# A depthwise convolution moved from TensorE to GpSimd in a hybrid RG-LRU and mLSTM block

### What is the reference?

```python
xn = rms_norm(x, g_pre)
proj = xn @ w_in                        # r_x r_z m_x m_z m_o m_i m_f gate_r gate_m
u = causal_dwconv(r_x, rg_conv_w, rg_conv_b)            # 4 taps per channel, and a bias
h_r = rg_lru(u, headwise(u, w_a) + b_a, headwise(u, w_x) + b_x, lam)
y_r = h_r * silu(r_z)
c = silu(causal_dwconv(m_x, ml_conv_w, ml_conv_b))
q, k, v = headwise(c, w_q), headwise(c, w_k) / 16, headwise(m_x, w_v)
h_m = mlstm_chunkwise(q, k, v, i_pre, logf)             # chunks of 128 tokens
h_m = norm(sigmoid(m_o) * h_m) * ml_norm_g + ml_skip * c
y_m = h_m * silu(m_z)
y = sigmoid(gate_r) * (y_r @ w_branch_r) + sigmoid(gate_m) * (y_m @ w_branch_m)
out = x + rms_norm(y @ w_out, g_post)
```

### What was edited?

The RG-LRU convolution is computed by GpSimd in float32: per half one tensor_scalar with the last tap and the bias, and then three times a tensor_scalar and an addition, each waiting for the one before. The diagonal weights, their matmuls and one of ScalarE's two read-outs go; a new step RU casts the result to bf16 on ScalarE. Both RC steps stand ahead of EH. The gate rows (GA, GB) move by one gap, the input rows (X2, X3) too, and in the first head's period the two merge steps of gap 1 move to later gaps. At the start, the first row's inverse root stands ahead of the first weight loads and casts.

```diff
@@ gap_steps
     if h == 3 and t < NT - 1:
-        gaps[0] += [("GA", t + 1, 0, 0)]
+        gaps[1] += [("GA", t + 1, 0, 0)]
...
-        counts = ((2, 2, 2, 2, 2, 0, 0, 0, 1, 1), (2, 1, 1, 2, 1, 0, 0, 0, 0, 1),
+        counts = ((2, 0, 2, 2, 2, 0, 0, 1, 1, 2), (2, 1, 1, 2, 1, 0, 0, 0, 0, 1),
...
         gaps[0] += [("X1", n, 0, a)]
-        gaps[1] += [("X2", n, 0, a)]
-        gaps[3] += [("X3", n, 0, a)]
-        gaps[4] += [("X1", n, 0, b)]
-        gaps[5] += [("X2", n, 0, b)]
-        gaps[7] += [("X3", n, 0, b)]
+        gaps[3] += [("X2", n, 0, a)]
+        gaps[4] += [("X3", n, 0, a), ("X1", n, 0, b)]
+        gaps[6] += [("X2", n, 0, b)]
+        gaps[8] += [("X3", n, 0, b)]
     if h == 3 and t < NT - 1:
         n = t + 1
-        gaps[2] += [("GB", n, 0, 0)]
-        gaps[3] += [("GB", n, 1, 0)]
-        gaps[4] += [("GB", n, 2, 0)]
+        gaps[3] += [("GB", n, 0, 0)]
+        gaps[4] += [("GB", n, 1, 0)]
+        gaps[5] += [("GB", n, 2, 0)]
@@ period
     yield ("RC", t, h, 0)
+    yield ("RC", t, h, 1)
     if prev:
         yield ("EH", *prev, 0)
-    yield ("RC", t, h, 1)
...
     yield ("DM", t, h, 0)
+    yield ("RU", t, h, 0)
     yield ("RG", t, h, 0)
     yield from gaps[2]
+    yield ("RU", t, h, 1)
     yield ("RG", t, h, 1)
@@ tensor_program
-            elif st == "RC":
...
-                for jj in range(4):
-                    inst = mm(b, dgR[:, s, jj, :], rxb[:, s, jj:jj + T], jj == 0, jj == 3)
-                inst.then_inc(pe_ru, 1)
             elif st == "RG":
-                q.wait_ge(a_u, 2 * n + 2)
+                q.wait_ge(a_u, n + 1)
@@ scalar_program
-            elif st == "RC":
-                q.wait_ge(pe_ru, n + 1)
+            elif st == "RU":
+                q.wait_ge(p_u, 7 * n + 7)
                 q.wait_ge(pe_rg, 2 * (n - 1))
-                q.act(ubf[:, s, :], bank(BANK["ru", n]), AF.Identity, bias=pv[:, PV_RCB, c:c + 1]).then_inc(a_u, 1)
-                q.wait_ge(v_b, n - 1)
-                q.act(u32[:, s, :], bank(BANK["ru", n]), AF.Identity, bias=pv[:, PV_RCB, c:c + 1]).then_inc(a_u, 1)
+                q.act(ubf[:, s, :], u32[:, s, :], AF.Copy).then_inc(a_u, 1)
@@ vector_program
-                q.cp(rxb[:, s, 3:3 + T], bank(BANK["rx", n])).then_inc(v_rxb, 1)
+                q.cp(rx32[:, s, 3:3 + T], bank(BANK["rx", n])).then_inc(v_rx, 1)
@@ gpsimd_program
-        q.wait_ge(ld_x[1], 16)
-        for ld in ahead[:4]:
-            first_weights(*ld)
...
                 q.tt(rstd[:, s:s + 1], ms[:, s:s + 1], neghalf[:, 0:1], ALU.pow).then_inc(p_rstd, 1)
+                if k == 0:
+                    q.wait_ge(ld_x[1], 16)
+                if k < 2:
+                    for ld in ahead[2 * k:2 * k + 2]:
+                        first_weights(*ld)
...
+            elif st == "RC":
+                n = 2 * g + s
+                c = 2 * i + s
+                q.wait_ge(v_rx, n + 1)
+                q.wait_ge(p_hiR, n + 1)
+                q.wait_ge(v_b, n - 1)
+                q.wait_ge(a_a, 2 * (n - 2) + 2)
+                q.ts(u32[:, s, :], rx32[:, s, 3:3 + T], pv[:, PV_RCW + 3, c:c + 1], pv[:, PV_RCB, c:c + 1],
+                     ALU.mult, ALU.add).then_inc(p_u, 1)
+                for jj in range(3):
+                    q.wait_ge(p_u, 7 * n + 1 + 2 * jj)
+                    q.ts(tr[:, s, :], rx32[:, s, jj:jj + T], pv[:, PV_RCW + jj, c:c + 1], 0.0,
+                         ALU.mult, ALU.add).then_inc(p_u, 1)
+                    q.wait_ge(p_u, 7 * n + 2 + 2 * jj)
+                    q.tt(u32[:, s, :], u32[:, s, :], tr[:, s, :], ALU.add).then_inc(p_u, 1)
```

More of the change, by code:

```diff
@@ L317, in build @@
     wif = sb("wif", [128, 8, 36], BF16)
-    dgR = sb("dgR", [128, 2, 4, 128], BF16)
     dgM = sb("dgM", [128, 2, 4, 128], BF16)
-    rxb = sb("rxb", [128, 2, 3 + T], BF16)
+    rx32 = sb("rx32", [128, 2, 3 + T])
     mxb = sb("mxb", [128, 2, 3 + T], BF16)
-    hisR = sb("hisR", [128, KC, 3], BF16)
+    hisR = sb("hisR", [128, KC, 3])
     hisM = sb("hisM", [128, KC, 3], BF16)
@@ L404, in build @@
     st_out = [sem("st_out0"), sem("st_out1"), sem("st_out2")]
-    pe_xT, pe_if, pe_gt, pe_rx, pe_ru, pe_rg, pe_rz = [
-        sem(n) for n in ("pe_xT", "pe_if", "pe_gt", "pe_rx", "pe_ru", "pe_rg", "pe_rz")]
+    pe_xT, pe_if, pe_gt, pe_rx, pe_rg, pe_rz = [
+        sem(n) for n in ("pe_xT", "pe_if", "pe_gt", "pe_rx", "pe_rg", "pe_rz")]
     pe_mx, pe_mc, pe_mz, pe_q, pe_qw, pe_kb, pe_vv, pe_mo = [
@@ L416, in build @@
         sem(n) for n in ("a_c", "a_cb", "a_mz", "a_q", "a_v", "a_to", "a_C", "a_hn", "a_tf", "a_ss2")]
-    v_set, v_xnT, v_gst, v_g, v_gx, v_rh, v_wt, v_rxb, v_u, v_b, v_hs, v_hh, v_yr = [
-        sem(n) for n in ("v_set", "v_xnT", "v_gst", "v_g", "v_gx", "v_rh", "v_wt", "v_rxb", "v_u", "v_b",
+    v_set, v_xnT, v_gst, v_g, v_gx, v_rh, v_wt, v_rx, v_u, v_b, v_hs, v_hh, v_yr = [
+        sem(n) for n in ("v_set", "v_xnT", "v_gst", "v_g", "v_gx", "v_rh", "v_wt", "v_rx", "v_u", "v_b",
                          "v_hs", "v_hh", "v_yr")]
@@ L424, in build @@
     v_y1, v_y2, v_yT, v_ob = [sem(n) for n in ("v_y1", "v_y2", "v_yT", "v_ob")]
-    p_set, p_rstd, p_dgR, p_hoR, p_hiR, p_dgM, p_hoM, p_hiM, p_c0, p_h0, p_scm, p_rs, p_ms, p_m2, p_rs2, p_out, p_wif = [
-        sem(n) for n in ("p_set", "p_rstd", "p_dgR", "p_hoR", "p_hiR", "p_dgM", "p_hoM", "p_hiM", "p_c0", "p_h0",
+    p_set, p_rstd, p_u, p_hoR, p_hiR, p_dgM, p_hoM, p_hiM, p_c0, p_h0, p_scm, p_rs, p_ms, p_m2, p_rs2, p_out, p_wif = [
+        sem(n) for n in ("p_set", "p_rstd", "p_u", "p_hoR", "p_hiR", "p_dgM", "p_hoM", "p_hiM", "p_c0", "p_h0",
                          "p_scm", "p_rs", "p_ms", "p_m2", "p_rs2", "p_out", "p_wif")]
@@ L463, in build @@
         elif st == "RX":
-            groups.append((("rx", n), [(v_rxb, n + 1)]))
-        elif st == "RC":
-            groups.append((("ru", n), [(a_u, 2 * n + 2)]))
+            groups.append((("rx", n), [(v_rx, n + 1)]))
         elif st == "RG":
@@ L983, in vector_program @@
                 q.wait_ge(pe_rx, n + 1)
+                q.wait_ge(p_u, 7 * (n - 2) + 7)
                 q.wait_ge(p_hoR, n - 1)
-                q.cp(rxb[:, s, 3:3 + T], bank(BANK["rx", n])).then_inc(v_rxb, 1)
+                q.cp(rx32[:, s, 3:3 + T], bank(BANK["rx", n])).then_inc(v_rx, 1)
             elif st == "QW":
@@ L1054, in vector_program @@
                     q.wait_ge(a_ti, 2 * m + 2)
-                    q.wait_ge(a_u, 2 * m + 2)
+                    q.wait_ge(a_u, m + 1)
                     q.stt(u32[:, p, :], ti[:, p, :], 1.0, u32[:, p, :], ALU.add, ALU.mult).then_inc(v_u, 1)
@@ L1147, in gpsimd_program @@
                 q.tt(rstd[:, s:s + 1], ms[:, s:s + 1], neghalf[:, 0:1], ALU.pow).then_inc(p_rstd, 1)
-                if k == 3:
+                if k == 0:
[3 more added lines that the diff above has]
+                        first_weights(*ld)
+                elif k == 2:
+                    q.wait_ge(p_set, 1)
+                    q.wait_ge(ld_wif, 16)
+                    q.cp(wif[:, :, 0:4], wif32[:, :, 0:4]).then_inc(p_wif, 1)
+                    q.cp(wif[:, :, 32:36], wif32[:, :, 4:8]).then_inc(p_wif, 1)
+                elif k == 3:
                     small = ((wqT, wqkv_d[0]), (wkT, wqkv_d[1]), (wv[:], wqkv_d[2]), (wa[:], wgate_d[0]),
                              (wx[:], wgate_d[1]))
[L1152 to L1155, removed]
+                    for dst, src in small:
+                        q.dma(dst[:, 0:2], src[:, 0:2]).then_inc(ld_head0, 16)
+                    for ld in ahead[4:10]:
                         first_weights(*ld)
@@ L1158, in gpsimd_program @@
                         q.dma(dst[:, 2:8], src[:, 2:8], max_dma_last_dim=4096).then_inc(ld_heads, 16)
+                    for ld in ahead[10:]:
+                        first_weights(*ld)
             elif st in ("DM", "DR"):
-                buf, hist, dg, row0 = (mxb, hisM, dgM, PV_MCW) if st == "DM" else (rxb, hisR, dgR, PV_RCW)
-                v_in, pec, p_ho, p_hi, p_dg = ((v_mxb, pe_mc, p_hoM, p_hiM, p_dgM) if st == "DM" else
-                                               (v_rxb, pe_ru, p_hoR, p_hiR, p_dgR))
+                buf, hist = (mxb, hisM) if st == "DM" else (rx32, hisR)
+                v_in, p_ho, p_hi = (v_mxb, p_hoM, p_hiM) if st == "DM" else (v_rx, p_hoR, p_hiR)
                 if g >= 0:
@@ L1172, in gpsimd_program @@
                 for e in range(2):
-                    q.wait_ge(pec, 2 * gn + e - 1)
+                    if st == "DM":
+                        q.wait_ge(pe_mc, 2 * gn + e - 1)
+                    else:
+                        q.wait_ge(p_u, 7 * (2 * gn + e - 1))
                     if (gn // 4) % NTILE == 0:
@@ L1178, in gpsimd_program @@
                         q.cp(buf[:, e, 0:3], hist[:, 2 * (gn % 4) + e, :]).then_inc(p_hi, 1)
[L1179 to L1184, removed]
+                if st == "DM":
+                    q.wait_ge(v_set, 1)
+                    for e in range(2):
+                        for jj in range(4):
```

(3 more changed lines are left out.)

### What does the profiler show before the change?

How to read it: one execution, slowest core, us unless ns; L and a number is a source line. 1 busy time by engine, 2 the same in 40 slices (tenths; PEclk the granted TensorE clock), 3 DMA queues, 4 the chain that set the end, 5 groups by cost and what they waited for, 6 DMA issues and landing times.

```text
span 1681.5 us, 27694 instructions; the slowest of 8 cores (1661.6 to 1681.5 us)
## 1 busy us (share of the span) xinstructions
PE 1534.3 (91%) x8800; PEld 801.2 (48%) x8800; DVE 1002.7 (60%) x2260; ACT 1045.6 (62%) x1732; POOL 494.1 (29%) x1167
## 2 busy tenths in 40 slices
PE   4788899988999989998999999999899989999895
PEld 2444444544455445554455454554455544555442
DVE  3457656666566556664566665666656655666632
ACT  4578646676477656775577755677657765666511
POOL 6433333333222340223322232222312234121303
PEclk9899899999999999999999999999999999999998
DMA  8997477678444374435644364442744437434663
GB/s 167 198 177 173 94 168 177 159 165 274 148 138 127 99 253 119 138 107 163 201 132 139 106 217 147 136 124 92 240 136 138 126 117 234 120 114 123 209 188 112
DMA packets 129414, 260.51 MB, mean 155 GB/s; under 512 B 14456, under 2 KB 16504, under 8 KB 129272
## 3 DMA queue, kind: packets, MB, share of 16 engines
q1 hardware_dynamic: 115928, 235.69, 45.5%
q0 software_dynamic: 13344, 23.07, 10.0%
HBM read 244.02 MB, written 37.75 MB: 168 GB/s over the span
## 4 chain that ended last, share of the span: by engine, by line
PE 63%; DMA 11%; DVE 9%; issue 7%; ACT 5%; POOL 3%; SPq 1%; POOLq 0%; DVEq 0%; ACTq 0%
PE ps L585 61%; DMA wbf<-s_ring 5%; DMA s_wx<-wgate 3%; DMA s_ring<-wbf 3%; ACT s_hn L63 1%; SPq L87 1%; DVE s_Cst L74 1%; DVE s_obuf L74 1%; DVE s_ti L74 1%; ACT s_c L63 1%; DVE s_scm L74 1%; DVE s_ymT L66 1%; PE ps L673 1%; PE ps L615 1%; DVE s_to_ L74 1%
## 5 line engine op out<-in xcount | busy, mean ns | idle before, releaser
L585 PE MATMUL ps<-s_xnT,s_ring 128*128 128x512 bf16 x3072 | 725.5, 386 | 23.9 <-ACT s_c L63 23.7
L585 PEld LDWEIGHTS ps<-s_xnT,s_ring 128*128 128x128 bf16 x3072 | 299.8, 99 | 363.8 <-issue 51.6
L63 ACT ACT_TABLE_LOAD x114 | 146.3, 1283 | 91.0 <-PE ps L585 88.5
L66 POOL TENSOR_TENSOR s_rs<-s_epsv,s_neghalf 128x4 f32<-128x4 f32 x32 | 41.4, 1293 | 429.8 <-DVE s_epsv L74 429.8
L585 PE MATMUL ps<-s_ymT,s_ring 128*128 128x512 bf16 x512 | 128.4, 396 | 18.5 <-DVE s_ymT L66 18.4
L63 ACT ACTIVATE s_trm<-ps 128x512 f32<-128x512 f32 x128 | 75.0, 600 | 92.2 <-PE ps L585 92.0
L585 PE MATMUL ps<-s_ring,s_yT 128*128 128x512 bf16 x512 | 117.3, 381 | 16.3 <-DMA s_ring<-wbf 14.6
L585 PE MATMUL ps<-s_ring,s_xnT 128*128 128x256 bf16 x1024 | 124.5, 276 | 0.1
L585 PE MATMUL ps<-s_yrT,s_ring 128*128 128x512 bf16 x512 | 123.3, 385 | 0.0
L74 DVE SCALAR_TENSOR_TENSOR s_y<-s_trm,ps 128x512 f32<-128x512 f32 x64 | 43.9, 686 | 128.0 <-PE ps L585 128.0
L63 ACT ACTIVATE s_to_<-ps 128x512 f32<-128x512 f32 x64 | 38.2, 597 | 123.2 <-PE ps L585 123.2
(11 more groups left out here) (156 smaller groups left out, 2685.5 us busy)
## 6 DMA issues: line engine op xcount, KB each, us to landing
s_ring<-wbf SPq DMA_DIRECT2D x624, 256.0 KB, 3.2
s_xt<-x SPq DMA_DIRECT2D x63, 512.0 KB, 4.4
s_ring<-wbig POOLq DMA_DIRECT2D x80, 256.0 KB, 7.7
wbf<-s_ring SPq DMA_DIRECT2D x80, 256.0 KB, 5.7
out<-s_xt SPq DMA_DIRECT2D x32, 512.0 KB, 6.8
s_yT<-wqkv POOLq DMA_DIRECT2D x2, 384.0 KB, 35.2
s_obuf<-x SPq DMA_DIRECT2D x1, 512.0 KB, 10.1
s_gpost_bc<-gpost SPq DMA_DIRECT2D x1, 512.0 KB, 20.0
```

The source lines that it names most:

```text
L63: return self.on(self.eng.activation(out, in_, func, **kw))
L66: return self.on(self.eng.tensor_tensor(out, a, b, op))
L585: return q.on(eng.matmul(out, lhsT, rhs, start=start, stop=stop))
```

### How fast was the old version?

| | before |
|---|---|
| time, median of 3 runs | 1683.03 us (1680.95 to 1690.86) |
| profiled execution: time, span of the slowest core | 1683.2 us, 1681.5 us |
| TensorE matmul | 1534.3 us busy (91%), 8800 instructions |
| VectorE | 1002.7 us (60%), 2260 |
| ScalarE | 1045.6 us (62%), 1732 |
| GpSimd | 494.1 us (29%), 1167 |
| chain that ended last | PE 63%, DMA 11%, DVE 9%, issue 7%, ACT 5%, POOL 3% |

### What did the forecast say?

TensorE, 91% busy, was taken to set the pace. Heads 1 and 2 +34 us, last head +35, first head -15 and start -2 summed to +52 us, 1735 us, range 1640 to 1800 us.

### Faster or slower?

Run time went up by 8.3%.

The kernel after takes 1824.52 us (median of 4 runs, 1822.34 to 1828.55) against 1682.97 us before: a ratio of 1.083, 95% interval 1.080 to 1.087. The profiled execution took 1822.3 us, its slowest core 1820.8 us.

The account below looks back on a forecast made before the run.

Parts of the forecast that it names:

- a chain of 16 us: GpSimd's convolution per period: 12.6 us of instructions, about 16 us with VectorE's exclusion, against 13.5 us available.
- the five VectorE products that were counted: VectorE's products of 0.69 us from two SBUF operands beside the chain, expected to lengthen it to about 16 us.
- VectorE's products of two SBUF operands and GpSimd's instructions exclude each other: In the chain's stretch, the two engines shut each other out, lengthening the chain from 12.6 to about 16 us.
- the size of the wait: TensorE at the gate matmuls: a wait of 3 us per period, plus 1 us more at a lowered clock.
- The first half's wait: TensorE at the first half's gate matmuls: no wait was forecast there.
- the sixteen periods of heads 1 and 2: Periods of heads 1 and 2: +2.1 us each from the wait and lowered clock less the saved matmuls, +34 us.
- Head 0: First head's periods: the wait against 1.9 us saved and the branch-product stall removed, 7 times -2.1 us, -15 us.
- The last head: Last head's periods: the skip product comes 5 us later behind the chain, delaying gate rows and TensorE, 7 times, +35 us.
- The start: Start of the kernel: the earlier first row gives -2 us.
- The strongest way to the other side: VectorE's products slip between GpSimd's instructions, chain under 14 us, most of 62 us kept: 1645 us; chance of faster 0.32.

### Why was the prediction right in its direction and wrong in its size?

The main cause: the convolution became a chain of fourteen GpSimd instructions in a row per period, which ends 17.7 us after the inverse root (a small GpSimd step that the chain follows in its queue), later than TensorE comes to the gate matmuls that need it. TensorE waits there for 201.6 us in all, and runs part of what follows at the lower of its two clock levels (granted clock 0.51 behind the longest of these waits). With one instruction per half in place of seven the loss of 8.3% was gone (0.998 of before), with five it was 3.4%; the steps that were moved with the change (merge, input rows, gate rows, start) by themselves made the kernel faster (0.983).

- That the change is slower, and by which mechanism, was right: the prediction set a chain of 16 us against 13.5 us that TensorE leaves it. It measured 17.7 us. GpSimd's addition alone took 1.26 us, not the 1.17 us taken from half of a longer one (0.5 us over six), and the gaps between dependent instructions, some 0.08 us each, were left out (1.1 us). What VectorE adds to the chain by shutting GpSimd out came out as forecast, 3.6 us for 3.45, but in part by luck: the five VectorE products that were counted cost 2.3 us, and 1.3 us came from two scans that were not.
- That VectorE's products of two SBUF operands and GpSimd's instructions exclude each other was right. With one operand of two of these products taken from PSUM they fell from 1.19 and 1.13 us to 0.69 us each, and the kernel from 1824.5 to 1764.3 us. The Trainium skill says as much on its page "SBUF — State Buffer", section "Who interferes with whom": a VectorE instruction with two SBUF inputs contends with a GpSimd instruction that reads SBUF, and the port pair that the two share is an exclusive lock. The traces agree: a product begun 0.12 us after GpSimd's addition took 1.69 us in place of 0.69. The prediction had read the exclusion in the kernel before, from a small VectorE product that took 1.23 us from 807.10 on in place of 0.15, beside this addition, which ended with it:

```profile
805.96 2.35 POOL L66 TENSOR_TENSOR s_xt<-s_obuf,s_xt 128x1024 f32<-128x1024 f32 x1 [4.70 <-DVE s_obuf L74]
```

- The step that failed is the size of the wait: one of 3 us per period at the gate matmuls of heads 0 to 2, at the second half alone. In these 24 periods it measured 4.9 us on average (116 us of the 201.6). In heads 1 and 2 the second half waited 2.8 us, about as forecast, but the first half waited too, mostly 1.4 to 1.9 us, and in head 0 behind the first tile it was the first half alone, with some 4.2 us. The first half's wait was a term put at nothing. Its cast to bf16 comes in ScalarE's queue behind a silu and a copy that wait for TensorE's own matmuls just ahead: with one instruction per half, and the result there some 10 us early, that place by itself cost 1.41 us in heads 1 and 2. The silu also waits for a VectorE product that the exclusion delays; in head 0 that is the larger part, as with the operands from PSUM its wait fell from 4.2 to 1.4 us (and the second half then waited 1.4 us too).
- In all, the sixteen periods of heads 1 and 2 lost 73 us, where 34 us had been forecast. Head 2 lost more than head 1 (a median of 5.9 us against some 3) with nearly the same waits, because the clock fell there: behind the second wait the granted clock was about 0.65 in head 2 and 1.00 in head 1, and ten matmuls behind head 2's second wait took 3.34 us, where sixteen take 3.61 us at a clock of 1.00 (head 0, past its waits).

```profile
898.95 3.61 PE L583 MATMUL ps<-s_xnT,s_ring 128*128 128x512 bf16 x16
...
997.01 3.34 PE L583 MATMUL ps<-s_xnT,s_ring 128*128 128x512 bf16 x10
```

- Head 0 was forecast at -15 us over seven periods and measured +5.3 us. Its stall before the branch product did go: with the moved steps alone a median period of head 0 fell from 51.2 to 46.7 us. The wait of 4.2 us for the cast and the lower clock behind it (0.69 in the period shown by the trace) took all of it back.
- The last head was forecast at +35 us over seven periods, those that prepare the next tile's gate rows, and these measured +58 us. The skip products, which were to come 5 us later, began 18.5 us behind the root's start in place of 11.7, and the gate rows with them. But the cast and the gate matmuls hang on the gate rows too through ScalarE's queue, so that TensorE stood for 11.25 us and its next eight matmuls took 3.60 us, not 1.89. The last head's period of the last tile was left out of the sum and lost 6 us.
- The start gained 2.9 us, with 2 us forecast. That the two agree is luck: other runs with the same order at the start reached the first root 3.2 to 10.8 us earlier than the kernel before.
- The strongest way to the other side, 1645 us, asked for a chain under 14 us. With five instructions per half the chain took 13.1 us, and the kernel was still at 1737.5 us: the first half's wait and one of 8.0 us in the last head stay. Even one instruction per half gave only 1678.5 us, and 1611.1 us once the casts were moved ahead in ScalarE's queue. So a short chain alone would not have been enough.

What stays open: how the 81 us that the PSUM operands did not give back divide among GpSimd's own instruction times, VectorE's other two-operand instructions and the clock. In the period shown they are 14.2 us and 1.7 us of the chain, but what each is worth in time was not measured. A buffer of their own for the gate rows, which would take their wait for the skip products away, was not tried.

### What carries over to other kernels?

Work moved off the busiest engine is worth what its new place lets through: here taking 256 matmuls off TensorE was worth 46 us (1656.8 to 1611.1) when a result in their place was ready in time, and cost 168 us (1656.8 to 1824.5) when the full replacement came late. Add up the new serial chain from its release to the instruction that consumes it, with the instructions of the other engines that exclude it and with every entry that stands ahead of the consumer in the in-order queue between them, and compare that with the slack of each kind of period by itself. A stall of TensorE can also cost what a lower clock takes from the matmuls behind it: 1.7 us for eight of them behind the longest stalls here.

### What did the runs show of the hardware?

- GpSimd's float32 addition of 128x512 took 1.26 us undisturbed and its tensor_scalar 0.69 us, against 0.69 us for VectorE's product of the same size. The Trainium skill's page "GPSIMD Engine Reference", section "3.1 Elementwise — side-by-side cycle accounting", gives GpSimd's addition as 1.96 times VectorE's at 2048 elements; the ratio here is 1.8 at 512.
- A cast with its input long ready still cost TensorE 1.41 us in each period of heads 1 and 2, and more in the others, by its place in an in-order queue; with the chain short, moving it was worth 67 us (1678.5 to 1611.1).
- TensorE's mean granted clock was 0.967 before, 0.939 after (profiled cores) and 0.972 with one instruction per half and the casts early. It does not follow the idle time as a sum: 147 us of idle time went with 0.967 before, and 174 us with 0.974 on a core of the run with one instruction per half. It was read behind single waits: 0.51 behind 11.25 us in the last head, 0.50 behind 4.60 us (full chain, first cast early), 0.52 behind 3.95 us in the kernel before, and 1.00 behind the waits of 1.69 and 2.81 us of head 1; but about 0.65 behind the 2.80 us of head 2, which the length of the wait does not explain. A lower clock took back 44 of the 62 us of removed matmuls (61.9 less the 18.1 us by which busy time fell); that these 44 us are the clock's alone is worked out from the two mean clocks, not measured by a run.
